# Attention values with the value tile stationary in column halves, and probabilities scaled ahead of the next maximum

## The chip, the cores and the metric

The kernel runs on one core of one Trainium2 chip. The metric is the device time of one execution in microseconds (us), the median of three runs. TensorE (PE in the rows, its weight loads PEld), VectorE (DVE), ScalarE (ACT), GpSimd (POOL) and SyncE (SP) each work through a queue of their own in order and meet at semaphores.

## The reference, cut to what matters

The program is two blocks of two layers on 512 tokens of width 1024. The change is in the attention of the second block: eight heads of 64 features with three kinds of keys (compressed, selected, windowed), each weighted by a gate, eight "fox" heads with a forget bias, and four heads of 128 features against 256 memory rows.

```python
def _masked_softmax(s, mask):
    s = jnp.where(mask, s.astype(jnp.float32), -jnp.inf)
    m = jnp.max(s, axis=-1, keepdims=True)
    m = jnp.where(jnp.isfinite(m), m, 0.0)
    e = jnp.exp(s - m)
    d = jnp.sum(e, axis=-1, keepdims=True)
    return e / jnp.where(d > 0.0, d, 1.0)
...
    o = g[..., 0, :] * to_bthd(o_c) + g[..., 1, :] * to_bthd(o_s) + g[..., 2, :] * to_bthd(o_w)
...
        o_a = o_a * jax.nn.silu(nsa_silu)
        o_b = _fox(fox_qkv, fox_f, fox_q_norm[l], fox_k_norm[l], fox_f_bias[l]) * jax.nn.silu(fox_silu)
        o_m = _memory_xattn(mem_q, mem_kv, mem_q_norm[l], mem_k_norm[l]) * jax.nn.silu(mem_silu)
```

With 512 tokens the 16 best blocks of 64 are never fewer than all blocks, so "selected" attends to every earlier token, as "windowed" and "fox" do.

## The kernel before, in words

Attention of a layer is a hand-written software pipeline of 128 tasks (`tasks_of`, L2028), one per step. A task is one kind of attention for one head (`j`, 0 or 1, of the pair `n`) and one tile `i` of 128 queries: `cmp` (both heads, 32 keys each), `sel`, `win` and `fox` (128 times (i+1) keys), `mem` (256 keys). The outer loop is over four pairs `n`; inside, the query tiles go two by two, (0, 3) and then (1, 2), their tasks alternating. A pair `n` takes 32 steps (`CHUNK`), called a round below: 4 rounds a layer, 8 in all.

A task passes these stations, each engine working some steps behind the first:

- TensorE, step `now`: the logits (`pe_logits`, L2097) into one of banks 0 to 2, once the exponential of three tasks ago has left that bank.
- VectorE, step `now`: the maximum (L2241), and its negative times the scale (L2255), the bias.
- ScalarE, step `now`: the exponential from the bank to `at_p` with its sum (L2172).
- VectorE, step `now + 2`: the sum's reciprocal (L2249), and for `sel` and `win` the product with the gate (L2266). In the queue these stand around the bias of the newer task.
- TensorE, step `now + 2`: `at_p` turned, 128 by 128 at a time, into bank 3 or 4 (`pe_turn`, L2133); ScalarE copies it to `at_pt` (L2161).
- TensorE, step `now + 4`: probabilities times values (`pe_output`, L2148) into bank 5 or 6, with the turned probabilities stationary (128 by 128) and the values moving (64 or 128 columns): rows are tokens.
- VectorE, step `now + 5`: the store (`dve_store`, L2306, ops L2317, L2321, L2323) scales the output by the factor and adds it into `o_rows`, and so frees the bank.

Within a step TensorE issues logits, values, turn, in this order. Three times a round it also computes a gate projection of 24 matmuls of 512 columns (`GATES`, L421 to L423) into bank 7, whose weights GpSimd splits (L2497, L2501) as soon as the projection before has freed the buffer. When a pair is done, TensorE turns its three `o_rows` back to features (`pe_back`, L2094, 12 transposes, steps 5, 7 and 9 of the next round), and VectorE multiplies them by the gate activation (`dve_back`, L2298). At the end of a layer six units of the merge projection stand between the last steps (`TAIL_MERGE`).

All matmuls on values are fp32, which the compiler issues as two passes.

## Time and profile before

| | |
|---|---|
| three runs | 2957.57, 2959.70, 2959.77 us; median 2959.7 |
| the profiled execution | 2957.38 us, span 2955.9 us |
| TensorE busy | 2913.9 us, 99% of the span |
| VectorE, ScalarE, GpSimd busy | 1511.9, 838.7, 1934.9 us |
| granted TensorE clock, mean | 0.999 |
| attention of block two | from about 1775 us to 2005 us, and again in the second layer |

Busy times are sums over an engine's records; a matmul's record lasts to its modelled end, so the pace of a stream is read from the starts of successive records, and a busy TensorE can still lose time. In a timeline, successive records of one line and shape are merged (x8) and the duration runs from the first start to the last end. "128\*64" is the part of the array that a matmul uses, rows by columns.

### The profile page before, as it was taken

The page shows a single profiled execution, that of the slowest core. Times are in us where ns is not written, and L with a number is a line of the kernel's source. Part 1 is how long each engine was busy: PE and PEld are TensorE (multiplying, and loading weights), DVE is VectorE, ACT ScalarE, POOL GpSimd, SP SyncE. Part 2 cuts the span into 40 slices and gives each one's busy share as a digit, 9 for nine tenths or more (in the row PEclk, how much of TensorE's full clock was granted, in tenths as well). Part 3 has the DMA queues.
Part 4 walks back from the last instruction along what each step waited for, and adds up shares of the span by engine and source line. Part 5 has one row for each costly group of instructions (what it writes and reads, how often), then busy time and mean ns, then how long its engine had stood idle before and what let it go on. Part 6 is the DMA issues. An engine that isn't in the chain of part 4 may idle for free.

```text
span 2955.9 us, 41384 instructions
## 1 busy us (share of the span) xinstructions
PE 2913.9 (99%) x15096; PEld 2451.5 (83%) x15096; DVE 1511.9 (51%) x3195; ACT 838.7 (28%) x1963; POOL 1934.9 (65%) x2192
## 2 busy tenths in 40 slices
PE   9999999999999999999999999999999999999999
PEld 8888888888888878888888888888888888888887
DVE  3444345577711775777124736663234654673332
ACT  1221223322211533222012226562102214563110
POOL 6656554899977788999775861226778673213776
PEclk9999999999999999999999999999999999999999
DMA  4222221222222222222323320112233331111222
GB/s 147 82 90 82 88 86 59 79 100 93 100 96 90 79 86 75 97 100 99 107 86 129 107 86 30 37 37 72 100 114 114 104 100 61 37 36 44 93 94 92
DMA packets 71497, 251.99 MB, mean 85 GB/s; under 512 B 8576, under 2 KB 9600, under 8 KB 70528
## 3 DMA queue, kind: packets, MB, share of 16 engines
q1 hardware_dynamic: 66976, 234.91, 23.8%
q10 hardware_dynamic: 4320, 14.42, 1.3%
q8 instruction: 123, 2.02, 0.3%
q14 instruction: 78, 0.64, 0.1%
HBM read 239.87 MB, written 2.10 MB: 82 GB/s over the span
## 4 chain that ended last, share of the span: by engine, by line
PE 91%; DVE 4%; POOL 2%; issue 2%; ACT 1%; DMA 0%; DVEq 0%; ACTq 0%; SPq 0%; POOLq 0%
PE bank L421 24%; PE bank L423 24%; PE bank L422 24%; PE bank L2148 4%; PE bank L2133 2%; POOL w_lo L2501 1%; PE bank L461 1%; PE bank L448 1%; PE bank L453 1%; PE bank L1537 1%; PE bank L449 1%; PE bank L2114 1%; DVE at_st L2241 1%; POOL w_hi L2497 1%; PE bank L1833 0%
## 5 line engine op out<-in xcount | busy, mean ns | idle before, releaser
L2501 POOL TENSOR_TENSOR w_lo<-w_raw,w_hi 128x256 fp32r<-128x256 f32 x1728 | 1401.0, 841 | 36.1
L2497 POOL TENSOR_SCALAR w_hi<-w_raw 128x1024 fp32r<-128x1024 f32 x432 | 491.3, 1137 | 954.2 <-PE bank L423 859.7
L421 PE MATMUL bank<-in_hi,w_hi 128*128 128x512 f32 x1408 | 554.7, 394 | 0.7 <-POOL w_lo L2501 0.7
L423 PE MATMUL bank<-in_hi,w_lo 128*128 128x512 f32 x1408 | 548.9, 390 | 0.0
L422 PE MATMUL bank<-in_lo,w_hi 128*128 128x512 f32 x1408 | 548.4, 390 | 0.0
L421 PE MATMUL bank<-z_hi,w_hi 128*128 128x512 f32 x976 | 391.9, 402 | 0.0
L423 PE MATMUL bank<-z_hi,w_lo 128*128 128x512 f32 x976 | 381.0, 390 | 0.0
L422 PE MATMUL bank<-z_lo,w_hi 128*128 128x512 f32 x976 | 380.2, 390 | 0.0
L423 PEld LDWEIGHTS bank<-in_hi,w_lo 128*128 128x128 f32 x1408 | 264.3, 188 | 55.4
L421 PEld LDWEIGHTS bank<-in_hi,w_hi 128*128 128x128 f32 x1408 | 264.6, 188 | 53.8 <-issue 1.1
L422 PEld LDWEIGHTS bank<-in_lo,w_hi 128*128 128x128 f32 x1408 | 264.7, 188 | 52.7
L423 PEld LDWEIGHTS bank<-z_hi,w_lo 128*128 128x128 f32 x976 | 183.2, 188 | 39.2
L422 PEld LDWEIGHTS bank<-z_lo,w_hi 128*128 128x128 f32 x976 | 183.6, 188 | 38.7 <-issue 2.9
L421 PEld LDWEIGHTS bank<-z_hi,w_hi 128*128 128x128 f32 x976 | 183.5, 188 | 38.3 <-issue 2.9
L2241 DVE TENSOR_REDUCE at_st<-bank 128x1 f32<-128x256 f32 (+4 forms) x256 | 113.3, 442 | 144.2 <-PE bank L2116 70.7
L2161 ACT ACTIVATE at_pt<-bank 128x256 f32<-128x256 f32 (+3 forms) x256 | 104.3, 407 | 169.8 <-PE bank L2133 167.7
L421 PE MATMUL bank<-ffn_hidden_hi,w_hi 128*128 128x512 f32 x384 | 149.7, 390 | 0.0
L423 PE MATMUL bank<-ffn_hidden_hi,w_lo 128*128 128x512 f32 x384 | 149.5, 389 | 0.0
L422 PE MATMUL bank<-ffn_hidden_lo,w_hi 128*128 128x512 f32 x384 | 149.5, 389 | 0.0
L683 DVE TENSOR_TENSOR out_squares<-out_squares,square 128x512 f32<-128x512 f32 x28 | 28.7, 1024 | 230.7 <-ACT square L674 230.5
L1188 DVE TENSOR_TENSOR ffn_raw<-bank,factor_wide 128x512 f32<-128x512 f32 x96 | 65.4, 684 | 116.2 <-PE bank L423 107.7
L2403 DVE TENSOR_TENSOR merge_g<-bank,z_factor_wide 128x512 f32<-128x512 f32 x48 | 32.2, 686 | 140.5 <-PE bank L423 140.5
(459 smaller groups left out, 5136.9 us busy)
## 6 DMA issues: line engine op xcount, KB each, us to landing
w_raw<-in_units SPq DMA_DIRECT2D x434, 512.0 KB, 3.4
o_all<-in_cmp_w ACTq DMA_DIRECT2D x4, 1024.0 KB, 5.8
x_res<-in_x ACTq DMA_DIRECT2D x4, 512.0 KB, 7.9
bias<-in_bias ACTq DMA_DIRECT2D x8, 256.0 KB, 2.6
mem_in<-in_mem ACTq DMA_DIRECT2D x2, 1024.0 KB, 7.8
nsa_q_hi<-nsa_q_hi SPq DMA_DIRECT2D x16, 128.0 KB, 2.3
nsa_q_lo<-nsa_q_lo SPq DMA_DIRECT2D x16, 128.0 KB, 2.3
out<-x_res ACTq DMA_DIRECT2D x4, 512.0 KB, 2.6
```

Source lines behind the costliest of these rows:

```text
L421: pe.matmul(out, hi[:, w], rh, start=start and n == 0, stop=False)
L422: pe.matmul(out, hi[:, w], rl, start=False, stop=False)
L423: last = pe.matmul(out, lo[:, w], rh, start=False, stop=stop and n == len(tiles) - 1)
L448: pe.matmul(out, c.w_hi[(first + u) % SLOTS][:, w], hi[:, k, :], start=k == 0, stop=False)
L1188: c.s.evicted.on(dve.tensor_tensor(c.raw[half][:, :], c.bank[2 * (n % 3) + half][:, :], z.wide, ALU.mult), ("up", layer, n, half))
L2133: m = pe.matmul(b[:, s * P:s * P + P], p[:, s * P:s * P + P], c.ident[:, :], is_transpose=True)
L2148: m = pe.matmul(o, pt[:, s * P:s * P + P], v, start=s == 0, stop=s == len(values) - 1)
L2161: c.s.turned_out.on(act.activation(c.at_pt[t.index % 3][:, 0:t.keys], c.bank[3 + t.index % 2][:, 0:t.keys], ACT.Copy), t.t)
L2241: dmax = step.on(dve.reduce_max(st[:, 0:t.heads], logits, AX_X))
L2403: c.s.evicted.on(dve.tensor_tensor(g[j], c.bank[j][:, :], z.wide, ALU.mult), ("merge", layer, i, j))
L2497: d = c.s.unit_hi.on(pool.tensor_scalar(c.w_hi[s][:, :], c.w_raw[s][:, :], 1.0, 0.0, ALU.mult, ALU.add))
L2501: last = pool.tensor_tensor(c.w_lo[s][:, w], c.w_raw[s][:, w], c.w_hi[s][:, w].bitcast(F32), ALU.subtract)
```

## The change

Values of `sel`, `win` and `fox` are computed for both heads of the pair together, in the step of the second head: the values (128 keys by 64 features) are stationary and the turned probabilities (128 keys by 128 queries) move. Head 0 writes partitions 0 to 63 of the bank and head 1 partitions 64 to 127, so the two stand in different column halves of the array. Outputs come out by feature: all of `cmp`, `sel` and `win` of two query tiles accumulate in bank 5, `fox` and `mem` in bank 6. ScalarE copies a bank once per two tiles and kind to `o_cols` (six copies a round), and the turn back to features and the stores go. Since the factor of a query now varies along the moving side, the probabilities are scaled instead, by VectorE, in place, in the step of the reciprocal; reciprocal and scaling now stand ahead of the newer task's maximum. The heads are ordered kind by kind; turn follows after 3 steps, values after 5, with 4 buffers of `at_p` and 5 of `at_pt`.

```diff
+P_RING, PT_RING = 4, 5
...
+TILE_PAIRS = ((0, 3), (1, 2))
+SIDE_BY_SIDE = ("sel", "win", "fox")
...
-        out = [Task(layer, n, i, 0, "cmp")] + [Task(layer, n, i, j, kind) for j in range(2) for kind in ("sel", "win")]
-        return out + [Task(layer, n, i, j, "fox") for j in range(2)] + [Task(layer, n, i, 0, "mem")]
+        out = [Task(layer, n, pair, i, 0, "cmp")] + [Task(layer, n, pair, i, j, kind) for kind in ("sel", "win", "fox") for j in range(2)]
+        return out + [Task(layer, n, pair, i, 0, "mem")]
...
+TURN_AFTER, VALUES_AFTER = 3, 5
+COLUMNS_OUT = {15: [("nsa", 0)], 5: [("fox", 1), ("mem", 1)]}
...
+def with_values(c, tasks, t):
+
+    return tasks[t.index + 2] if t.kind in SIDE_BY_SIDE and t.j == 0 else t
...
-        if n and step in BACK:
-            pe_back(pe, c, layer, n - 1, BACK[step], 6 if now == TASKS + 7 else 7)
...
     b, p = c.bank[u], probabilities(c, t)
-    pe.wait_ge(*c.s.exponentials[t.t])
+    pe.wait_ge(*c.s.scaled[t.t])
...
+    if with_values(c, tasks, t) is not t:
+        return
+    u = 6 if t.kind in ("fox", "mem") else 5
+    cols = out_columns(t)
...
-    pe_free(pe, c, u)
-    for s, v in enumerate(values):
-        m = pe.matmul(o, pt[:, s * P:s * P + P], v, start=s == 0, stop=s == len(values) - 1)
+    first = t.kind in ("cmp", "fox") and t.i == TILE_PAIRS[t.pair][0]
+    if first:
+        pe_free(pe, c, u)
+    if t.kind in SIDE_BY_SIDE:
+        both = [tasks[t.index - 2], t]
+        sides = [values_of(c, x) for x in both]
+        for s in range(t.tiles):
+            for x, side in zip(both, sides):
+                rows = slice(x.j * HD, (x.j + 1) * HD)
+                m = pe.matmul(c.bank[u][rows, cols], side[s], c.at_pt[x.index % PT_RING][:, s * P:s * P + P], start=first and s == 0,
+                              stop=s == t.tiles - 1, skip_group_check=True)
...
+    c.s.columns_out.on(act.activation(c.o_cols[of][:, a:b + 1:b - a, :], src, ACT.Copy), (kind, layer, n, pair))
...
-        if 0 <= now - 5 < TASKS:
-            dve_store(dve, c, tasks[now - 5])
+        if 0 <= now - 2 < TASKS:
+            dve_total(dve, c, tasks[now - 2])
+            dve_scale(dve, c, tasks[now - 2])
...
     o = c.o_all[:, n + 4 * j, :]
-    dve.wait_ge(*c.s.rows_turned["back", layer, n, j])
+    dve.wait_ge(*c.s.columns_out[("nsa", "fox", "mem")[j], layer, n, 1])
...
+    elif t.which is not None:
+        col = 3 * t.n + 12 * t.j + t.which
+        m = dve.tensor_scalar(p[:, 0:t.keys], p[:, 0:t.keys], st[:, 8:9], c.gate[:, t.i, col:col + 1], ALU.mult, ALU.mult)
+    else:
+        m = dve.tensor_scalar(p[:, 0:t.keys], p[:, 0:t.keys], st[:, 8:9], None, ALU.mult)
+    c.s.scaled.on(m, t.t)
```

How the instructions stand, at two places. First TensorE in the second half of the first round, tiles (1, 2), where the `sel` values of the 384-key tile are computed; in these rows the output stands left of the arrow and the two operands right of it, each row is one matmul of the program, and the names in brackets are the semaphores waited for. Before, one head:

```order
L2121 MATMUL bank2<-sel_k_parts1_176,nsa_q_hi1_195 128x384 [waits exponentials_done]
L2122 MATMUL bank2<-sel_k_parts1_176,nsa_q_lo1_180 128x384
L2123 MATMUL bank2<-mask_bf_150,ident_bf_151 128x128
L2148 MATMUL bank6<-sel_v_181,at_pt1_256 128x64 [waits output_stored,turned_copied_out]
L2148 MATMUL bank6<-sel_v_181,at_pt1_256 128x64 x2
L2133 MATMUL bank4<-ident_60,at_p0_252 128x128 [waits turned_copied_out,exponentials_done]
L2133 MATMUL bank4<-ident_60,at_p0_252 128x128 x2
```

Now, both heads in one group (fp32, so two passes for each row):

```order
L2122 MATMUL bank2<-fox_k_247,fox_q_first_264 128x256 [waits vector_step_done,function_applied,output_stored,exponentials_done]
L2123 MATMUL bank2<-fox_rhs_189,fox_base_head_196 128x256
L2124 MATMUL bank2<-mask_bf_150,ident_bf_151 128x128
L2166 MATMUL bank5<-at_pt4_260,sel_v_181 64x128 [waits turned_copied_out]
L2166 MATMUL bank5<-at_pt1_257,sel_v_181 64x128
L2166 MATMUL bank5<-at_pt4_260,sel_v_181 64x128
L2166 MATMUL bank5<-at_pt1_257,sel_v_181 64x128
L2166 MATMUL bank5<-at_pt4_260,sel_v_181 64x128
L2166 MATMUL bank5<-at_pt1_257,sel_v_181 64x128
L2141 MATMUL bank4<-ident_60,at_p3_255 128x128 [waits turned_copied_out,probabilities_scaled]
L2141 MATMUL bank4<-ident_60,at_p3_255 128x128 x2
```

The six value matmuls of two heads stand together between full-width logits and full-width transposes, 64 output partitions each, alternating between the two heads' `at_pt`; the wait for a stored output is gone, and the turn waits for scaled probabilities.

Second, VectorE in the second round, at the first fox task of tile 3, whose maximum is taken over 512 logits in bank 1 (outputs stand left of the arrow, a reduction's with the size of the output). Before:

```order
L2317 SCALAR_TENSOR_TENSOR o_rows10_261<-bank5,at_st2_163,o_rows10_261 128x64 [waits output_stored,vector_step_done,values_weighted]
L2241 TENSOR_REDUCE at_st1_162<-bank1 128x1 [waits output_stored,logits_ready]
L2249 RECIPROCAL at_st5_166<-at_st5_166 128x1 [waits exponentials_done]
L2255 TENSOR_SCALAR at_st1_162<-at_st1_162 128x1 [waits vector_step_done]
L2266 TENSOR_SCALAR at_st5_166<-at_st5_166,gate_rows_187 128x1 [waits vector_step_done]
L2303 TENSOR_TENSOR o_lo_167<-o_all_168,mem_o_hi_251 128x512 [waits hi_done]
```

Now:

```order
L2338 RECIPROCAL at_st5_166<-at_st5_166 128x1 [waits exponentials_done]
L2355 TENSOR_SCALAR at_p1_253<-at_p1_253,at_st5_166,gate_rows_187 128x512 [waits vector_step_done]
L2284 TENSOR_REDUCE at_st1_162<-bank1 128x1 [waits probabilities_scaled,logits_ready]
L2290 TENSOR_SCALAR at_st1_162<-at_st1_162 128x1 [waits vector_step_done]
L2328 TENSOR_TENSOR o_lo_167<-o_all_168,mem_o_hi_251 128x512 [waits hi_done]
```

The store ahead of the maximum is gone, and so is the gate product; reciprocal and a scaling of up to 512 elements stand where the store stood, so the maximum comes behind the wait for the exponential of two steps ago.

## Rows read from the trace of the kernel before

**Rows 1.** Chain that ended last, from the page: shares of the span by engine.

```profile
PE 91%; DVE 4%; POOL 2%; issue 2%; ACT 1%; DMA 0%; DVEq 0%; ACTq 0%; SPq 0%; POOLq 0%
```

**Rows 2.** Timeline of GpSimd (us: start, duration), a round's first split and the next's.

```profile
1847.02 1.04 POOL L2497 TENSOR_SCALAR w_hi<-w_raw 128x1024 fp32r<-128x1024 f32 x1 [29.37 <-PE bank L423]
...
1907.36 1.04 POOL L2497 TENSOR_SCALAR w_hi<-w_raw 128x1024 fp32r<-128x1024 f32 x1 [26.60 <-PE bank L423]
```

**Rows 3.** Windows: length, each engine's busy us (instructions), granted clock, DMA share, GB/s.

```profile
1840.00:1900.00 60.00, 57.59 (x400) 49.27 (x400) 39.63 (x167) 36.90 (x114) 12.00 (x15) 1.00 0.12 36
```

**Rows 4.** Timeline of TensorE's matmuls behind a gate projection: start, duration to the last end.

```profile
1906.58 0.39 PE L422 MATMUL bank<-z_lo,w_hi 128*128 128x512 f32 x1
1906.81 0.39 PE L423 MATMUL bank<-z_hi,w_lo 128*128 128x512 f32 x1
...
1908.84 1.06 PE L2148 MATMUL bank<-win_v,at_pt 128*128 128x64 f32 x8
1909.73 0.61 PE L2133 MATMUL bank<-ident,at_p 128*128 128x128 f32 x4
1910.18 0.60 PE L2109 MATMUL bank<-mem_k,mem_q 128*128 128x256 f32 x2
1910.61 0.33 PE L2148 MATMUL bank<-fox_v,at_pt 128*128 128x64 f32 x2
```

**Rows 5.** Timeline around two small tiles: matmuls out of one, weight loads into one.

```profile
1634.43 0.22 PE L1863 MATMUL bank<-both_layers_cols,cmp_hidden 128*64 128x64 f32 x1
...
1634.80 0.28 PE L422 MATMUL bank<-mem_lo,w_hi 128*128 128x256 f32 x1
1634.92 0.28 PE L423 MATMUL bank<-mem_hi,w_lo 128*128 128x256 f32 x1
...
1578.31 0.19 PEld L1537 LDWEIGHTS bank<-consts,ep_sq 128*128 128x128 f32 x1
1578.52 0.19 PEld L1565 LDWEIGHTS bank<-ident,gate_cols_and_forget 32*128 32x128 f32 x2
```

**Rows 6.** Groups of VectorE: of the whole span, then of 1840 to 1900 by shape.

```profile
L2317 DVE SCALAR_TENSOR_TENSOR o_rows<-bank,at_st,o_rows 128x64 f32<-128x64 f32 x128 | 35.5, 277 | 0.3
...
L2323 DVE TENSOR_SCALAR o_rows<-bank,at_st 128x64 f32<-128x64 f32 (+1 forms) x96 | 29.1, 303 | 38.8 <-PE bank L2148 38.5
...
L2266 DVE TENSOR_SCALAR at_st<-at_st,gate_rows 128x1 f32<-128x1 f32 x128 | 26.4, 206 | 0.0
...
L2249 DVE RECIPROCAL at_st<-at_st 128x1 f32<-128x1 f32 x27 | 4.1, 152 | 0.0
L2241 DVE TENSOR_REDUCE at_st<-bank 128x1 f32<-128x512 f32 x6 | 4.1, 685 | 0.3 <-PE bank L2116 0.2
L2255 DVE TENSOR_SCALAR at_st<-at_st,nsa_minus 128x1 f32<-128x1 f32 x16 | 3.4, 213 | 0.0
```

**Rows 7.** Timeline: block one's scalings on VectorE, beside a GpSimd split and alone.

```profile
110.16 1.48 POOL L2501 TENSOR_TENSOR w_lo<-w_raw,w_hi 128x256 fp32r<-128x256 f32 x2
...
110.18 0.85 DVE L994 TENSOR_SCALAR logit<-logit,share 128x256 f32<-128x256 f32 x1
...
492.37 0.29 DVE L993 TENSOR_SCALAR logit<-logit,near_share 128x128 f32<-128x128 f32 x1
...
492.58 0.35 DVE L994 TENSOR_SCALAR logit<-logit,share 128x256 f32<-128x256 f32 x1
```

**Rows 8.** Groups of ScalarE by shape, 1840 to 1900.

```profile
L2161 ACT ACTIVATE at_pt<-bank 128x256 f32<-128x256 f32 x10 | 3.8, 379 | 5.6 <-PE bank L2133 5.6
...
L2172 ACT ACTIVATION_READ_ACCUMULATOR at_p<-bank,at_st,nsa_scale 128x1 f32 x16 | 3.2, 200 | 0.0
L2172 ACT ACTIVATE at_p<-bank,at_st,nsa_scale 128x512 f32<-128x512 f32 x4 | 3.1, 777 | 0.1
```

**Rows 9.** Waits of TensorE's matmuls, 1775 to 2750: us, times, longest.

```profile
PE bank L2148 <- DVE o_rows L2323: 7.1, 14, 0.8
PE bank L2148 <- DVE o_rows L2321: 5.1, 12, 0.5
```

More of the change, by code:

```diff
@@ L2086, in pe_attend @@
             pe_merge_unit(pe, c, layer, z, 0, 5)
-def pe_back(pe, c, layer, n, j, b):
-    pe.wait_ge(*c.s.stored["rows", layer, n, j])
-    pe_free(pe, c, b)
-    for i in range(TT):
-        m = pe.matmul(c.bank[b][:, i * P:i * P + P], c.o_rows[n % 2][j][:, i, :], c.ident[:, :], is_transpose=True)
-    c.s.rows_turned.on(m, ("back", layer, n, j))
-    c.free[b] = c.s.gated["back", layer, n, j]
 def pe_logits(pe, c, t):
@@ L2145, in pe_output @@
     pe.wait_ge(*c.s.turned_out[t.t])
-    pe_free(pe, c, u)
-    for s, v in enumerate(values):
-        m = pe.matmul(o, pt[:, s * P:s * P + P], v, start=s == 0, stop=s == len(values) - 1)
+    first = t.kind in ("cmp", "fox") and t.i == TILE_PAIRS[t.pair][0]
[10 more added lines that the diff above has]
+    else:
+        for s, v in enumerate(values_of(c, t)):
+            m = pe.matmul(c.bank[u][:, cols], v, c.at_pt[t.index % PT_RING][:, s * P:s * P + P], start=first and s == 0,
+                          stop=s == t.tiles - 1, skip_group_check=True)
     c.s.weighted.on(m, t.t)
-    c.free[u] = c.s.stored[t.t]
+    if t.i == TILE_PAIRS[t.pair][1] and t.kind in ("win", "mem"):
+        c.free[u] = c.s.columns_out["nsa" if t.kind == "win" else "mem", t.layer, t.n, t.pair]
 def act_attend(act, c, layer):
@@ L2174, in act_attend @@
             c.s.exponentials.on(m, t.t)
+        p, step = divmod(now, CHUNK // 2)
+        if step in COLUMNS_OUT:
+            for kind, pairs_ago in COLUMNS_OUT[step]:
+                if 0 <= p - pairs_ago < 8:
+                    act_columns_out(act, c, layer, kind, *divmod(p - pairs_ago, 2))
         n, step = divmod(now, CHUNK)
@@ L2279, in dve_attend @@
         if n and r in BACK:
-            dve_back(dve, c, layer, n - 1, BACK[r], 6 if now == TASKS + 7 else 7)
+            dve_back(dve, c, layer, n - 1, BACK[r])
 def dve_silu_half(dve, c, layer, z, n, j):
@@ L2303, in dve_back_lo, with dve_total @@
     c.s.lo_done.on(dve.tensor_tensor(c.o_lo[:, n + 4 * j, :], c.o_all[:, n + 4 * j, :], c.o_hi[j][:, n, :].bitcast(F32), ALU.subtract), ("back", layer, n, j))
-def dve_store(dve, c, t):
-    st, o = c.at_st[t.index % 6], c.bank[5 + t.index % 2][:, 0:t.width]
-    kind = {"fox": 1, "mem": 2}.get(t.kind, 0)
-    out = c.o_rows[t.n % 2][kind][:, t.i, t.j * HD:t.j * HD + t.width]
-    factor = st[:, 8:9] if t.which is None else st[:, 10:11]
-    dve.wait_ge(*c.s.weighted[t.t])
-    dve.wait_ge(*c.s.dve_step["factor", t.t])
-    if t.n >= 2 and t.kind in ("cmp", "fox", "mem"):
-        dve.wait_ge(*c.s.rows_turned["back", t.layer, t.n - 2, kind])
-    if t.kind in ("sel", "win"):
-        dve.wait_ge(*c.s.stored[t.t - 2])
-        m = dve.scalar_tensor_tensor(out, o, factor, out, ALU.mult, ALU.add)
-    elif t.kind == "cmp":
-        def heads(ap):
-            return ap.rearrange("p (g d) -> p g d", d=HD)
-        m = dve.tensor_tensor(heads(out), heads(o), st[:, 10:12].unsqueeze(2).to_broadcast([P, 2, HD]), ALU.mult)
-    else:
-        m = dve.tensor_scalar(out, o, factor, None, ALU.mult)
-    d = c.s.stored.on(m, t.t)
-    c.s.stored.value["rows", t.layer, t.n, kind] = d[1]
+def dve_total(dve, c, t):
+    st, step = c.at_st[t.index % 6], c.s.dve_step
+    dve.wait_ge(*c.s.exponentials[t.t])
+    if t.kind == "cmp":
+        step.on(dve.tensor_scalar(st[:, 6:8], st[:, 4:6], 0.5, None, ALU.max), ("total", t.t))
+    else:
+        step.on(dve.reciprocal(st[:, 8:9], st[:, 4:5]), ("total", t.t))
@@ new lines, in dve_scale @@
+def dve_scale(dve, c, t):
+    st, p = c.at_st[t.index % 6], probabilities(c, t)
+    dve.wait_ge(*c.s.dve_step["total", t.t])
+    if t.kind == "cmp":
+        step = c.s.dve_step
+        heads = p[:, 0:2 * NCP].rearrange("p (g n) -> p g n", n=NCP)[:, :, 0:NC]
+        d = step.on(dve.reciprocal(st[:, 8:10], st[:, 6:8]))
+        dve.wait_ge(*d)
+        d = step.on(dve.tensor_tensor(st[:, 10:12], st[:, 8:10], c.gate[:, t.i, 3 * t.n:3 * t.n + 13:12], ALU.mult))
+        dve.wait_ge(*d)
+        m = dve.tensor_tensor(heads, heads, st[:, 10:12].unsqueeze(2).to_broadcast([P, 2, NC]), ALU.mult)
+    elif t.which is not None:
+        col = 3 * t.n + 12 * t.j + t.which
+        m = dve.tensor_scalar(p[:, 0:t.keys], p[:, 0:t.keys], st[:, 8:9], c.gate[:, t.i, col:col + 1], ALU.mult, ALU.mult)
+    else:
+        m = dve.tensor_scalar(p[:, 0:t.keys], p[:, 0:t.keys], st[:, 8:9], None, ALU.mult)
+    c.s.scaled.on(m, t.t)
```

84 lines of the change are left out of this document (38 added, 46 removed).

## Prediction

> **What bounds the kernel now.** First the chain of waits [rows 1]: TensorE is 91% of it, so only what shortens TensorE's stream shortens the kernel. Then the timeline and the windows of the stage that the change touches, attention of block two: 8 rounds (one pair of heads each, 32 steps; 4 rounds per layer). GpSimd's first weight split of a round returns after 60.3 us [rows 2], so a round takes that. In 60 us of it TensorE is busy 57.6, VectorE 39.6, ScalarE 36.9 and GpSimd 12.0, at a granted clock of 1.00 [rows 3], the 2.4 GHz level. TensorE is the bound, with 2.4 us of idleness. The timeline of TensorE gives its pace [rows 4]: a gate pass of 512 columns 0.23 us; the 8 value passes of a 512-key task (two for each of 4 key tiles, as fp32 takes two) from 1908.84 to 1909.73, 0.111 each though they stream only 64 columns; 4 transposes from there to 1910.18, 0.112; two fp32 passes of 256 columns from 1910.18 to 1910.61, 0.215. So a pass costs the larger of its weight load (128 columns, 0.11) and its stream (fp32: 0.108 for 128 columns).
>
> **The change part by part, per round.** TensorE:
> - Turning the outputs back goes: 12 transposes by 0.112 = -1.3 us.
> - The old `sel`, `win` and `fox` values go: 60 matmuls, 120 passes by 0.111 [rows 4] = -13.4 us. They become 120 passes with 64 stationary and 128 moving columns. Alone each is bound by its stream, 0.108. The two heads of a pair use different column halves, so their streams may overlap. The order is head 0 pass 1, pass 2, head 1 pass 1, pass 2: pass 2 of one head can run beside pass 1 of the other, so two passes take 0.108, and a group of s key tiles (2s+1) by 0.108. A round has 12 groups with 30 key tiles: 72 by 0.108 = +7.8 us. No row here has two streams at once. Bounds: 7.8 if all overlap, 13.0 (120 by 0.108) if none do. I take 7.8, because the halves share neither weights nor output partitions; the other end is the first rival.
> - `mem` and `cmp` values swap operands at full width: load 0.11 before, stream 0.108 now, nothing.
> - Each group stands between logits or transposes of full width (the first order above), so the tile shape changes 24 times a round. The nearest rows are two small-tile matmuls ahead of attention [rows 5]. Going out of 64 columns, the last matmul began at 1634.43 and the next stream at 1634.68 (the one behind it at 1634.80, less the 0.12 to the one after): 0.25 instead of 0.11, so 0.14 lost. Going into a 32-row tile, the load came 0.21 after the last one (1578.31 to 1578.52) instead of 0.11: 0.10 lost. A stream of 128 columns takes about 0.05 longer to finish. Bounds 0.10 to 0.20; I take 0.14, the row whose tile is the one used here: 24 by 0.14 = +3.4 us (2.4 to 4.8).
>
> TensorE's sum: -1.3 - 13.4 + 7.8 + 3.4 = -3.5 us.
>
> The Trainium skill's "TensorE: Matmul & The Clock Gate", Part 3, says that matmuls on different column tiles run together, about 4 ns apart, but start and end in order; no row here shows it. By it the values would come to the 7.8 above, without it to 13.0.
>
> VectorE: the stores and gate multiplications go, 35.5 + 29.1 + 26.4 us [rows 6] and 32 `cmp` stores at about 0.3: 100 us over 8 rounds, -12.5. Scalings come. Block one has the nearest ones, 0.29 for 128 and 0.35 for 256 elements [rows 7], which continued give 0.40 and 0.46 for 384 and 512: 6 by 1.50, 4 `mem` by 0.35, 4 `cmp` by about 0.25: +11.4. With two factors in one pass they may run at the pace of the maximum (0.69 at 512 [rows 6]); that would add 2 us. VectorE's total hardly moves, but its order does: a scaling now stands ahead of the next maximum (the second order above). Over two steps the maximum, bias, exponential, sum read-out, reciprocal and scaling form a loop: 0.69 + 0.21 + 0.78 + 0.20 + 0.15 + 0.46 = 2.5 us for 512 keys [rows 6, 8]. TensorE's average step pair, 57.6 less the gates' 72 by 0.23 and the 1.3, takes 39.7 / 16 = 2.5 now and (39.7 - 13.4 + 11.2) / 16 = 2.3 afterwards. So in the four `sel` and `win` pairs with 512 keys VectorE and ScalarE would set the pace, by 0.2 each: +0.8; with 384 keys the loop is 0.3 shorter. Against that, TensorE's waits for VectorE's stores end, 7.1 + 5.1 us [rows 9], -1.5 a round, since the value banks are now freed by one copy per tile pair. And scalings that meet GpSimd's splits run longer (second rival, 4.4 us at most); a quarter of that, +1.1. Net +0.5 (-1.5 to +2.5).
>
> ScalarE: six output copies of 256 columns by 0.38 [rows 8] = 2.3 us on 36.9 of 60, each consumed two or more steps later: nothing, as long as ScalarE stays below TensorE. Turn and values each come a step later; the rings of four and five buffers pay for it, and at a layer's end the merge units cover the later step. No DMA is added or moved; SP's and GpSimd's queues keep their order.
>
> Sum: -3.5 + 0.5 = -3.0 us a round, 8 rounds: **-24 us**. The profiled execution took 2957.4 us (span 2955.9), 2.3 below the median of the three runs, 2959.7, and at the low end of their spread. 2957.4 - 24 = 2933.4; I give 2934. The forecast's own range is 2917 to 2951 (-5 to -0.8 a round). A measurement of this kernel can tell some 0.2% (6 us) from no change.
>
> **The rivals.**
> 1. *The halves do not overlap*, so the change doesn't do what it says: the values cost 13.0 instead of 7.8, TensorE's sum is +1.7 a round, 8 by 1.7 = +14: 2971, slower. For it: the fp32 streams run at half the column rate of the gate's (0.215 for 256 against 0.23 for 512), and a matmul's two passes must follow one another, so overlap needs exact alternation. Against: nothing is shared but the moving port. It decides from the point at which less than two fifths of the 5.2 us are saved (1.7 + 0.5 of 5.2).
> 2. *VectorE becomes the bound.* A 256-element scaling took 0.35 alone and 0.85 beside a GpSimd weight split [rows 7]: 0.5 more. In attention GpSimd works in three bursts of 4 us a round [rows 2, 3], each just behind a gate projection, when VectorE has a backlog; some nine scalings would fall into them: 4.4 us. With the loop's 0.8 all on the path: 5.2 - 3.5 = +1.7 a round, 2971; with half of the 4.4, 2953. I put it at 2961. Against: VectorE has 20 us of idleness in 60.
> 3. *Changing the tile shape is free* where loads ahead hide it: -3.5 - 3.4 + 0.5 = -6.4 a round, 2906. Against it: both places of rows 5.
>
> The Trainium skill's "SBUF — State Buffer" says of the port pair that VectorE and GpSimd share that it is locked for a whole instruction while the other engine fully blocks. The 0.35 and 0.85 agree with it. By this rule the 4.4 us apply whenever a scaling meets a split.
>
> **How the numbers follow.** Forecast 50%, rival one 27%, two 15%, three 8%. Faster by over 0.2%: 48 of the forecast's 50, 8 of rival three, 1 of two: 0.57. Slower: 23 from rival one, 6 from two: 0.29. The rest, 0.14, is no change. The range 2910 to 2974 takes in the forecast's own range, both ends of rival two, and rival one with 3 us above it; half of rival three and a few parts in a hundred of rival one stay outside.
>
> **What would show it.** Right: value matmuls of tile 128*64 whose starts come in pairs, 8 of a group of two key tiles within about 0.6 us; some 0.1 to 0.2 us lost between a group and the next full-width stream; TensorE's waits for `o_rows` gone; a round of about 57 us. Wrong: starts 0.11 apart without overlap (rival one); TensorE waiting for scaled probabilities or logits banks by 3 us or more a round, with scalings of 0.8 us and more (rival two); no time lost around a group (rival three). A round of 60 us with TensorE less busy would show that TensorE's sum held and the +0.5 did not.

## The result, and the profile after

The changed kernel takes 2977.1 us (median of 4 runs, 2976.8 to 2978.0), the kernel before in the same session 2958.6: ratio 1.0063, 95% interval 1.0051 to 1.0076. It is slower by 18.4 us, where 24 us less was forecast, and 3 us above the range. The profiled execution took 2976.8 us (span 2975.3). Of the runs below, one execution of e6_max_first_room, the profiled one, took 4115.6 us at a mean granted clock of 0.65, and its ratio leaves it out.

The chain that ended last, from the page of the changed kernel (shares of the span), against [rows 1]:

```profile
PE 86%; DVE 7%; issue 3%; ACT 2%; POOL 2%; DMA 0%; ACTq 0%; SPq 0%; POOLq 0%; DVEq 0%
```

TensorE gave up 5 points of the chain and VectorE took 3. Now the windows of the changed kernel: four rounds, two of each layer, measured from gate projection to gate projection, and the eight `sel` and `win` steps of the query tiles 0 and 3 (128 and 512 keys in turn) by TensorE's logits. Columns as in [rows 3].

```profile
1845.53:1907.97 62.44, 55.32 (x392) 41.58 (x390) 44.64 (x149) 37.84 (x117) 11.85 (x15) 1.00 0.12 35
1907.97:1970.50 62.53, 56.34 (x389) 42.26 (x390) 45.39 (x154) 38.83 (x120) 11.83 (x15) 0.97 0.12 35
2556.34:2620.56 64.22, 57.91 (x392) 43.42 (x390) 45.44 (x152) 39.03 (x121) 11.83 (x15) 0.95 0.11 34
2620.56:2685.07 64.51, 57.68 (x392) 43.27 (x390) 45.45 (x152) 39.00 (x121) 11.83 (x15) 0.95 0.12 34
1892.34:1904.47 12.13, 9.04 (x69) 6.64 (x69) 10.79 (x40) 10.31 (x35) 0.00 (x0) 1.00 0.01 2
```

The same stretch in the windows of the kernel before, and its first such round of the second layer:

```profile
1887.17:1898.42 11.25, 10.75 (x88) 9.34 (x87) 10.66 (x47) 10.30 (x33) 0.00 (x0) 1.00 0.01 2
2543.68:2604.02 60.34, 57.94 (x403) 49.50 (x402) 40.21 (x172) 36.90 (x114) 12.00 (x15) 1.00 0.12 36
```

A round took 60.3 us [rows 2]. At a granted clock of 1.00 it takes 62.4 now, 2.1 more. The two rounds of the second layer, at a mean of 0.95, take 64.2 and 64.5; the same four windows of the kernel before all stand at 1.00 and at 60.3 or 60.4. So two things make up the loss: waits, and the clock. Against 62.4, the two rounds at 0.95 alone put the clock's part at some 4 us of the 18, an estimate; the first rounds of the layers, at 0.95 and 0.98, have none at 1.00 beside them.

In the round at 1.00 TensorE is busy for 55.3 us of 62.4, where it was 57.6 of 60 [rows 3]: it has less to do and stands still longer. VectorE is busy for 44.6 us instead of 39.6. In the stretch, TensorE's busy time fell from 10.75 to 9.04 us (its turns back to features are gone from it), and still it takes 0.9 us longer. Before, TensorE and VectorE were both nearly full there, with ScalarE at 10.30 us not far behind; now VectorE is the fullest.

What TensorE waits for is told by the view of one line, L2141, the transposes of the probabilities, in the changed kernel:

```profile
its engine sat idle before it (us, times) until:
  DVE at_p L2355: 66.7, 115
  DVE at_p L2357: 27.2, 56
```

They wait until VectorE has scaled the probabilities (L2355 with two factors, L2357 with one). This view adds up the idle time ahead of weight loads and ahead of matmuls, so its 94 us count some time twice, and so do the counts at one line in the experiments below; they compare runs with each other. Ahead of the matmuls alone, as in [rows 9], it is 34 us over 8 rounds:

```profile
PE bank L2141 <- DVE at_p L2355: 24.1, 45, 1.1
PE bank L2141 <- DVE at_p L2357: 9.6, 20, 0.7
```

The waits for `o_rows` [rows 9] are gone, as forecast.

The values themselves went better than forecast. TensorE's timeline of the changed kernel, one group of four key tiles with both heads:

```profile
1904.83 0.22 PE L2124 MATMUL bank<-mask_bf,ident_bf 128*128 128x128 bf16 x1
1904.97 1.09 PE L2166 MATMUL bank<-at_pt,sel_v 128*64 128x128 f32 x16
1906.00 0.44 PE L2141 MATMUL bank<-ident,at_p 128*128 128x128 f32 x2
```

16 passes stand between 1904.97 and 1906.00: 1.03 us with the shape change behind them, where 16 by 0.111 [rows 4] were 1.78. Single records show the passes of the two heads starting 7 ns apart and a new pair every 0.109 us, the second pair 0.160 behind the first. So a group takes 2s by 0.109 and 0.05 for its first pair, not (2s+1). The Trainium skill's "TensorE: Matmul & The Clock Gate", Part 3, says that matmuls on different column tiles run side by side, about 4 ns apart; the trace agrees, with 7 ns and for fp32 as well. The shape change shows as 0.10 us on top of 0.109 behind the last pair (1905.789 to 1905.999) and 0.09 ahead of the first (0.15 from L2124, a 0.06 us pass). With the 0.05 that is 0.24 a group, 2.9 us a round, against 3.4 forecast.

### The profile page after: what moved, and what is told of

The parts are those of the page before. It is cut to its first block, busy times and chain, and to the rows that moved or that the text cites. A ratio compares the mean times of both kernels' runs of the same rounds, so it can differ in the third digit from the quotient of the medians.

```text
span 2975.3 us, 40654 instructions
## 1 busy us (share of the span) xinstructions
PE 2905.5 (98%) x15000; PEld 2398.5 (81%) x15000; DVE 1556.5 (52%) x3067; ACT 853.8 (29%) x2011; POOL 1938.0 (65%) x2192
## 4 chain that ended last, share of the span: by engine, by line
PE 86%; DVE 7%; issue 3%; ACT 2%; POOL 2%; DMA 0%; ACTq 0%; SPq 0%; POOLq 0%; DVEq 0%
PE bank L424 24%; PE bank L426 24%; PE bank L425 24%; DVE at_st L2284 2%; POOL w_lo L2534 1%; PE bank L464 1%; PE bank L451 1%; PE bank L456 1%; PE bank L2141 1%; PE bank L1540 1%; PE bank L2166 1%; PE bank L452 1%; DVE at_st L2290 1%; PE bank L1836 1%; POOL w_hi L2530 0%
## 5 line engine op out<-in xcount | busy, mean ns | idle before, releaser
L2284 DVE TENSOR_REDUCE at_st<-bank 128x1 f32<-128x256 f32 (+4 forms) x256 | 113.0, 441 | 107.2 <-PE bank L2124 55.6
L2141 PE MATMUL bank<-ident,at_p 128*128 128x128 f32 x544 | 110.5, 301 | 40.0 <-DVE at_p L2355 24.1
L686 DVE TENSOR_TENSOR out_squares<-out_squares,square 128x512 f32<-128x512 f32 x28 | 28.9, 1030 | 229.0 <-ACT square L677 228.8
```

Source lines behind the costliest of these rows:

```text
L2141: m = pe.matmul(b[:, s * P:s * P + P], p[:, s * P:s * P + P], c.ident[:, :], is_transpose=True)
L2284: dmax = step.on(dve.reduce_max(st[:, 0:t.heads], logits, AX_X))
```

## The experiments

Each is measured against the kernel before in its own session (median 2957.3 to 2959.8), and the ratio is to that.

| run | edit to the changed kernel | us | ratio (95%) |
|---|---|---|---|
| changed kernel | none | 2977.1 | 1.0063 (1.0051 to 1.0076) |
| e1_max_first | VectorE's old order | 2979.1 | 1.0068 (1.0054 to 1.0081) |
| e2_no_scaling | scalings left out | 2932.6 | 0.9911 (0.9897 to 0.9924) |
| e3_more_room | turn and values one step later | 2968.6 | 1.0038 (1.0025 to 1.0050) |
| e4_heads_in_turn | head 0, then head 1 | 2982.2 | 1.0079 (1.0065 to 1.0093) |
| e5_pool | scalings on GpSimd | 2989.5 | 1.0106 (1.0092 to 1.0120) |
| e6_max_first_room | e1 and e3 together | 2944.2 | 0.9954 (0.9940 to 0.9967) |
| e7_pool_room | e5 and e3 together | 2961.4 | 1.0008 (0.9999 to 1.0017) |
| e8_one_factor | no branch gate in `sel`, `win` | 2975.2 | 1.0050 (1.0036 to 1.0064) |
| e9_scale_later | e3, scaling of three steps earlier | 2978.7 | 1.0062 (1.0049 to 1.0076) |
| e10_max_first_room | e6 again | 2946.7 | 0.9956 (0.9943 to 0.9970) |
| e11_pool_max_first | e1, e3, e5, two-operation form | 2936.8 | 0.9923 (0.9910 to 0.9935) |
| e12_apart | e9, reciprocal a step ahead | 2959.6 | 1.0004 (0.9995 to 1.0013) |
| e13_apart_more_room | e12, turn five steps later | 2957.0 | 0.9994 (0.9985 to 1.0003) |
| e14_before_side_by_side | kernel before, VectorE's order | 2966.5 | 1.0031 (1.0019 to 1.0042) |

**Is it the scalings?** (e2_no_scaling)

```diff
-        step.on(dve.reciprocal(st[:, 8:9], st[:, 4:5]), ("total", t.t))
+        m = dve.reciprocal(st[:, 8:9], st[:, 4:5])
+    c.s.scaled.on(m, t.t)
...
 def dve_scale(dve, c, t):
+    pass
```

> The scalings of the probabilities are left out (the output is neither normalised nor weighted by the branch gates); the turn waits for the reciprocal only. Theory VectorE (the scalings on VectorE, by their time or by their lateness, cost all of the loss): TensorE's own saving of 4 to 6 us a round is seen, the time is 2910 to 2930, and the waits at the turn fall from 67 + 27 us to under 20. Rival TensorE (the new tile shapes and the slower clock are the loss, the scalings are covered): above 2955, with the waits gone and PE's busy time unchanged.

2932.6 us. A round in its windows:

```profile
1836.76:1893.94 57.18, 54.14 (x391) 41.47 (x390) 31.74 (x113) 37.49 (x120) 11.52 (x15) 1.00 0.12 38
```

57.2 us, 3.2 less than before, and 2932.6 lies 2.6 above the first theory's range, far below the rival's: the new values are worth about what the prediction gave them, and all of the loss, 5.3 us a round, hangs on the scalings. The waits did not fall below 20: TensorE still sat 28.9 us before L2141 until the reciprocal, so the turn is tight even without scalings.

**Is it TensorE's time?** (e4_heads_in_turn)

```diff
-        for s in range(t.tiles):
-            for x, side in zip(both, sides):
+        for x, side in zip(both, sides):
+            for s in range(t.tiles):
```

> The value passes of a group go through all key tiles of the first head and then through those of the second, so that neighbouring passes use the same column half. If passes overlap only between the halves, a pass now costs 0.215 instead of 0.109 us, some 52 passes a round, +5.5 us of TensorE a round. Theory TensorE bound: all of it shows, +35 to +45 us (3012 to 3022). Theory VectorE: in the stretches where TensorE waits 10 us a round for scaled probabilities most of it is covered, +5 to +25 us (2982 to 3002). If passes don't overlap by halves but for another reason: no change, 2977.

2982.2 us. TensorE's timeline, a group as above:

```profile
1903.83 1.58 PE L2166 MATMUL bank<-at_pt,sel_v 128*64 128x128 f32 x16
```

Its first and last passes start 1.31 us apart (1903.825 to 1905.134), where they did 0.82: the second head still begins beside the first one's fifth pass, so more than half of the overlap was lost, not all of it. 0.49 us for four key tiles is 3.7 us a round for 30, 29 us in all. The time rose by 5, which the intervals hardly tell from nothing. A round at a clock of 1.00 took 63.3 us against 62.4: by that, some three quarters of this TensorE work are covered by something else.

**Order and room, one by one and together** (e1_max_first, e3_more_room, e6_max_first_room)

```diff
-        if 0 <= now - 2 < TASKS:
-            dve_total(dve, c, tasks[now - 2])
-            dve_scale(dve, c, tasks[now - 2])
...
             dmax = step.on(dve.reduce_max(st[:, 0:t.heads], logits, AX_X))
+        if 0 <= now - 2 < TASKS:
+            dve_total(dve, c, tasks[now - 2])
...
             c.s.maximum.on(m, t.t)
+        if 0 <= now - 2 < TASKS:
+            dve_scale(dve, c, tasks[now - 2])
```

> VectorE goes back to the order of the kernel before in a step (maximum, reciprocal of two steps earlier, bias, and the scaling last); all else is as in the changed kernel. Theory order (the scaling ahead of the next maximum delays the exponential, and that is the loss): the time falls below the changed kernel's 2977 to 2955 or less, and the waits for scaled probabilities at the turn shrink. Theory latency (from a step's exponentials to its turn there is too little room, whichever comes first): the scaling now ends later for the turn of the same step, TensorE waits there at least as long as now, and the time is 2975 to 2990. Theory throughput (VectorE is full in the sel and win stretches): within 8 us of the changed kernel, since the same work is done; the reciprocal again lies between the maximum and its bias, which is worth 0.08 us a step at most, 18 us in all 224 steps if all of it counted.

The second edit, alone in e3_more_room and with the first in e6_max_first_room (even steps have at most 256 keys, so that the rings fit):

```diff
-P_RING, PT_RING = 4, 5
+P_RING, PT_RING = 6, 6
...
-        self.at_p = [a.take(f"at_p{j}", [P, T]) for j in range(P_RING)]
-        self.at_pt = [a.take(f"at_pt{j}", [P, T]) for j in range(PT_RING)]
+        self.at_p = [a.take(f"at_p{j}", [P, T if j % 2 else M]) for j in range(P_RING)]
+        self.at_pt = [a.take(f"at_pt{j}", [P, T if j % 2 else M]) for j in range(PT_RING)]
...
-TURN_AFTER, VALUES_AFTER = 3, 5
-COLUMNS_OUT = {15: [("nsa", 0)], 5: [("fox", 1), ("mem", 1)]}
+TURN_AFTER, VALUES_AFTER = 4, 6
+COLUMNS_OUT = {0: [("nsa", 1)], 6: [("fox", 1), ("mem", 1)]}
```

> Turn and values come one step later (4 and 6 steps after the logits), with rings of six tiles whose even slots are 256 columns wide, so that they fit. VectorE does the same work in the same order. Theory latency (the loop logits, maximum, bias, exponential, reciprocal, scaling, turn is too long for its steps): the waits at the turn go from 67 + 27 us to under 30, a round falls from 62.45 to 58 or less, the time to 2920 to 2945. Theory throughput (VectorE's chain itself, 10.79 us of 12.13 busy, is what sets the pace of the sel and win stretches): 2960 to 2980, and TensorE waits for the maximum and the exponential (at the logits' bank) or still at the turn.

> VectorE's order of the kernel before (maximum, reciprocal, bias, scaling last) together with the later turn and values and rings of six. Theory order (with room at the turn, the scaling ahead of the maximum is what holds up the exponentials, for which TensorE's logits waited 34 times, 16.6 us in e3_more_room's chain): 2945 to 2960, those waits gone. Theory work (the stretches hold as much VectorE work as TensorE work, in whichever order): within 6 us of e3_more_room's 2968.6.

Alone the order gives nothing (2979.1): the scaling now ends last in its step, and the turn waits for it instead (144 us counted at L2141, where the changed kernel has 104). Alone the room gives 8.5 us (2968.6), less than half of the loss. In e3_more_room the waits at the turn are nearly gone, and TensorE waits one place earlier, at the `sel` and `win` logits (L2129), for banks that the exponentials free:

```profile
  ACT at_p L2196: 44.8, 84
```

Of these, 16.6 us stand ahead of the matmuls. So more room mostly moved the wait. Together the two take 2944.2 us, faster than both kernels. Its repetition, e10_max_first_room, gave 2946.7 and this round in the windows:

> The same kernel as e6_max_first_room, for a profile beside its times: 2944 again; the waits of the sel and win logits for exponentials (16.6 us in e3_more_room's chain) under 5, the waits at the turn for scaled probabilities between those of e3_more_room and those of the changed kernel.

```profile
1841.85:1900.15 58.30, 55.73 (x391) 41.52 (x389) 40.53 (x149) 37.43 (x120) 12.13 (x15) 1.00 0.12 37
```

58.3 us, with VectorE busy for 40.5 instead of 44.6: the same instructions, 4 us less. TensorE's waits at L2129 fell to 3.9 us, and those at the turn for VectorE to 19.0 + 11.8 + 8.8.

**Which property of the order costs: two theories** (e9_scale_later, e12_apart)

My first theory was a loop: exponentials, reciprocal, scaling, maximum of two steps later, exponentials again. e9_scale_later breaks it, since the scaling ahead of the maximum then belongs to three steps earlier (both edits on e3_more_room):

```diff
-        if 0 <= now - 2 < TASKS:
-            dve_total(dve, c, tasks[now - 2])
-            dve_scale(dve, c, tasks[now - 2])
+        if 0 <= now - 3 < TASKS:
+            dve_total(dve, c, tasks[now - 3])
+            dve_scale(dve, c, tasks[now - 3])
```

> e3_more_room with one number changed: VectorE scales, still ahead of the next maximum, the probabilities of three steps earlier instead of two. The amount of VectorE work and its order in a step stay; a turn again follows its scaling by one step, as in the changed kernel. What goes is one dependency: the maximum of a step no longer stands behind the exponentials of two steps earlier. Theory loop (exponentials, reciprocal, scaling, maximum of two steps later, bias, exponentials: a ring in which no engine is full but whose members wait for each other; it sets the pace in e3_more_room): 2940 to 2952, as e6_max_first_room with its 2944. Theory delay (a maximum that comes after a scaling is later by that scaling's 0.35 to 0.55 us, dependency or not): within 6 us of e3_more_room's 2968.6. In between: both.

2978.7: the loop theory fell, and the delay theory's range, which ends at 2974.6, was missed too. Without the dependency but with a turn as tight as in the changed kernel it is no faster than that. What the loop theory overlooked is in VectorE's timeline of the changed kernel, two steps of the stretch above:

```profile
1899.80 0.16 DVE L2338 RECIPROCAL at_st<-at_st 128x1 f32<-128x1 f32 x1
1899.99 0.34 DVE L2355 TENSOR_SCALAR at_p<-at_p,at_st,gate_rows 128x128 f32<-128x128 f32 x1
1900.26 0.28 DVE L2284 TENSOR_REDUCE at_st<-bank 128x1 f32<-128x128 f32 x1
1900.57 0.21 DVE L2290 TENSOR_SCALAR at_st<-at_st,nsa_minus 128x1 f32<-128x1 f32 x1
1900.70 0.15 DVE L2338 RECIPROCAL at_st<-at_st 128x1 f32<-128x1 f32 x1
1900.89 0.55 DVE L2355 TENSOR_SCALAR at_p<-at_p,at_st,gate_rows 128x512 f32<-128x512 f32 x1
1901.36 0.68 DVE L2284 TENSOR_REDUCE at_st<-bank 128x1 f32<-128x512 f32 x1
1902.07 0.21 DVE L2290 TENSOR_SCALAR at_st<-at_st,nsa_minus 128x1 f32<-128x1 f32 x1
```

The bias (L2290) starts 0.71 after a maximum of 0.68, the scaling 0.19 after a reciprocal of 0.15: each waits for its neighbour. The maximum starts 0.47 after a scaling of 0.55, which it does not need. Over the stage the former stand 36 ns apart and the latter overlap by 83. In the kernel before, the reciprocal stood between maximum and bias. e12_apart puts it back there, and takes the scaling's reciprocal one step ahead (the edit to e9_scale_later):

```diff
-        if 0 <= now - 3 < TASKS:
-            dve_total(dve, c, tasks[now - 3])
+        if 0 <= now - 3 < TASKS:
             dve_scale(dve, c, tasks[now - 3])
...
             dmax = step.on(dve.reduce_max(st[:, 0:t.heads], logits, AX_X))
+        if 0 <= now - 2 < TASKS:
+            dve_total(dve, c, tasks[now - 2])
```

> As e9_scale_later (the scaling of three steps earlier stands ahead of the maximum, turn one step after it), but the reciprocal that it needs is taken a step before, between the maximum and its bias. So no VectorE instruction follows the one that it waits for: in e9_scale_later's rows such neighbours stand 36 ns apart (maximum to bias 35, reciprocal to scaling 37), and neighbours that don't depend on each other overlap by 83 ns; two such places a step, some 0.2 us a step, 6 us of VectorE a round. The work, the scaling ahead of the maximum and the distance to the turn stay. Theory hand-overs (the changed order put VectorE's dependent instructions side by side, and in the stretches where VectorE is the pace that is what the order costs): 2940 to 2955, as e6_max_first_room. Theory delay (a scaling ahead of the maximum is what costs): within 8 us of e9_scale_later's 2978.7.

2959.6 us, 17 to 19 less (ratio 1.0004 against 1.0062), between the ranges of the two theories: hand-overs cost much, but not all. A little of it is the clock, as e9_scale_later's second layer stands at 0.95. Rounds at 0.97, e9_scale_later and then e12_apart:

```profile
1847.60:1910.70 63.10, 56.49 (x392) 42.37 (x390) 45.43 (x153) 38.51 (x120) 11.73 (x15) 0.97 0.12 34
1842.92:1903.96 61.04, 56.73 (x389) 42.05 (x390) 42.30 (x153) 38.05 (x120) 11.72 (x15) 0.97 0.12 36
```

2.1 us a round, some 16 for eight. VectorE's timeline of e12_apart, two steps of the same sizes (L2356, L2283, L2339, L2291 are the changed kernel's L2355, L2284, L2338, L2290):

```profile
1897.68 0.54 DVE L2356 TENSOR_SCALAR at_p<-at_p,at_st,gate_rows 128x512 f32<-128x512 f32 x1
1898.14 0.28 DVE L2283 TENSOR_REDUCE at_st<-bank 128x1 f32<-128x128 f32 x1
1898.34 0.15 DVE L2339 RECIPROCAL at_st<-at_st 128x1 f32<-128x1 f32 x1
1898.45 0.21 DVE L2291 TENSOR_SCALAR at_st<-at_st,nsa_minus 128x1 f32<-128x1 f32 x1
1898.59 0.34 DVE L2356 TENSOR_SCALAR at_p<-at_p,at_st,gate_rows 128x128 f32<-128x128 f32 x1
1898.84 0.69 DVE L2283 TENSOR_REDUCE at_st<-bank 128x1 f32<-128x512 f32 x1
1899.44 0.15 DVE L2339 RECIPROCAL at_st<-at_st 128x1 f32<-128x1 f32 x1
1899.56 0.21 DVE L2291 TENSOR_SCALAR at_st<-at_st,nsa_minus 128x1 f32<-128x1 f32 x1
```

With 0.13 for the last bias, the two steps take VectorE 2.01 us here (1897.68 to 1899.69) and 2.40 in the changed kernel (1899.80 to 1902.20), for the same eight instructions.

**The rest of the order's price** (e13_apart_more_room, e14_before_side_by_side)

```diff
-TURN_AFTER, VALUES_AFTER = 4, 6
-COLUMNS_OUT = {0: [("nsa", 1)], 6: [("fox", 1), ("mem", 1)]}
+TURN_AFTER, VALUES_AFTER = 5, 7
+COLUMNS_OUT = {1: [("nsa", 1)], 6: [("fox", 1), ("mem", 1)]}
```

The edit is to e12_apart.

> e12_apart with the turn five and the values seven steps after the logits, on the same rings. The scaling still stands ahead of the next maximum; only the room between it and its turn grows to two steps. Theory room (what is left in e12_apart against e6_max_first_room's 2944 is the waits for scaled probabilities at the turn, 54 + 10 + 12 us of idle time): 2940 to 2950, those waits under 25 us in all. Theory delay (the maximum behind the scaling is late by 0.35 to 0.55 us, and the exponentials with it): within 5 us of e12_apart's 2959.6, and TensorE waits for exponentials at the logits instead, as in e3_more_room (45 us).

2957.0. The waits at the turn fell to 18 us as the theory of room asked, but the time came out as the theory of delay said; TensorE's wait at the `sel` and `win` logits (L2129) grew from 4.6 to:

```profile
  ACT at_p L2196: 18.7, 33
```

The time hides two things that nearly cancel. Its rounds did become shorter:

```profile
1841.26:1900.31 59.05, 55.56 (x387) 41.77 (x390) 40.85 (x148) 37.33 (x118) 12.02 (x15) 1.00 0.12 37
1900.31:1960.85 60.54, 56.87 (x387) 42.16 (x390) 43.86 (x159) 38.65 (x124) 12.02 (x15) 0.97 0.12 36
```

At 0.97 that is 0.5 us less than in e12_apart. From the first layer's last gate projection to the second layer's first, though, it takes 491.0 us where e12_apart takes 487.3, and behind the last one 1.8 us more. Against e10_max_first_room, whose maximum comes first, a round at 1.00 is 0.75 us longer (59.05 and 58.30), some 6 us in all: so much of the 10 to 13 us between the two goes with the maximum behind the scaling at most, as the longer pipeline's other waits were not separated from it.

e14_before_side_by_side moves, in the kernel before, the reciprocal and the branch factor ahead of the maximum (`dve_attend`, L2243 to L2266), and nothing else:

```diff
+        if 0 <= now - 2 < TASKS:
...
+                d = step.on(dve.reciprocal(sa[:, 8:9], sa[:, 4:5]), ("factor", a.t))
...
+                step.on(dve.tensor_scalar(sa[:, 10:11], sa[:, 8:9], c.gate[:, a.i, col:col + 1], None, ALU.mult), ("factor", a.t))
         if now < TASKS:
...
             dmax = step.on(dve.reduce_max(st[:, 0:t.heads], logits, AX_X))
```

> The kernel before, with only VectorE's order in a step changed: reciprocal and branch factor of two steps earlier first, then maximum and bias, so that dependent instructions stand side by side as in the changed kernel; no scaling, no other change. If the hand-overs cost by themselves, wherever VectorE is busy for 10.66 of 11.25 us as in the sel and win stretches of that kernel: 2966 to 2985. If they cost only in the changed kernel, where the scalings have filled VectorE, or behind a turn with no room: 2957 to 2962.

2966.5, ratio 1.0031, at the low end of the first range: the order costs there too, with no scaling at all. VectorE's waits for exponentials ahead of the maximum are 1.6 us in all, so they are not the cause; that the maximum now stands behind two small instructions was not separated from the hand-overs. A round of its windows:

```profile
1842.98:1903.83 60.85, 58.21 (x403) 49.54 (x402) 42.05 (x169) 36.93 (x115) 12.03 (x15) 1.00 0.12 36
```

VectorE 42.05 us of 60.85, against 39.63 of 60 [rows 3].

**The scalings' size** (e8_one_factor, e5_pool, e7_pool_room, e11_pool_max_first)

```diff
-        m = dve.tensor_scalar(p[:, 0:t.keys], p[:, 0:t.keys], st[:, 8:9], c.gate[:, t.i, col:col + 1], ALU.mult, ALU.mult)
+        m = dve.tensor_scalar(p[:, 0:t.keys], p[:, 0:t.keys], st[:, 8:9], None, ALU.mult)
```

> The changed kernel with the scaling of the sel and win steps by the reciprocal alone (the branch gates of these two branches are left out of the output). By the rows 0.085 us less in each of 128 scalings, 10.9 us in all of VectorE's time. If VectorE's time sets the pace of these stretches, 7 to 11 us less than 2977; if the lateness of the scaling at the turn is hidden in half of the steps, about 5; if VectorE is covered, nothing.

2975.2. The second factor is 0.06 us, not 0.085 (286 instead of 346 ns for 128 elements), 7.7 us of VectorE in all; the time fell by 2 to 4 us, but the two intervals overlap, so its share on the path stays open.

In e5_pool and e7_pool_room `dve_scale` keeps the compressed branch's factor only, and GpSimd scales, between the pieces of its weight splits:

```diff
+def pool_scale(pool, c, t):
...
+        m = pool.tensor_scalar(p[:, 0:t.keys], p[:, 0:t.keys], st[:, 8:9], c.gate[:, t.i, col:col + 1], ALU.mult, ALU.mult)
...
+        m = pool.tensor_scalar(p[:, 0:t.keys], p[:, 0:t.keys], st[:, 8:9], None, ALU.mult)
...
+    for now in range(TASKS + 4):
+        if 0 <= now - 2 < TASKS:
+            pool_scale(pool, c, tasks[now - 2])
...
+            if now < TASKS:
+                next(pieces, None)
```

> All scalings of probabilities go from VectorE to GpSimd (VectorE keeps totals, reciprocals and the two small steps of the compressed branch's factor); during the attention GpSimd's weight splits are cut into five pieces, one a step, between its scalings. Rings and steps are those of the changed kernel. Estimate from GpSimd's own rows (128x1024 in 1.14 us): 0.25 to 0.65 us a scaling, some 14 us a round beside 12 us of splits, so GpSimd has room. Theory VectorE's work (the sum of VectorE's serial operations sets the pace of the sel and win stretches): without 14 us a round VectorE no longer does, 2935 to 2955. Theory lateness (a scaling must only be early enough for its turn): GpSimd scales later than VectorE did, by the semaphore's way and by up to 1.1 us behind a piece of a split, and the time stays at 2965 to 2990, with TensorE waiting at the turn for at_p from GpSimd.

> As e5_pool, with turn and values one step later and the rings of six. Theory VectorE's work: both the lateness and the work are gone, 2925 to 2945, near the kernel without scalings (2933), so faster than both kernels. Rival (what is left in e3_more_room, 34 waits of the sel and win logits for exponentials, has another source than the scalings on VectorE: the rings, ScalarE, or the reciprocal, maximum and bias by themselves): 2955 to 2970 as there.

2989.5 and 2961.4: in the first, lateness at the turn decides, as the second theory said. The second fell into its rival's range, but for a reason that neither theory had, and that holds for the first as well: of 146 us counted at the turn in e5_pool, 87 stand behind the same instruction. GpSimd's groups by shape in e7_pool_room:

```profile
L2362 POOL TENSOR_SCALAR at_p<-at_p,at_st 128x256 f32<-128x256 f32 x48 | 44.2, 925 | 9.5 <-DVE at_st L2338 9.5
...
L2360 POOL TENSOR_SCALAR at_p<-at_p,at_st,gate_rows 128x256 f32<-128x256 f32 x32 | 17.7, 553 | 11.5 <-DVE at_st L2338 10.5
```

The scaling with one operation (L2362, `fox` and `mem`) takes longer than that with two. e11_pool_max_first adds a multiplication by one, and VectorE's maximum first:

```diff
-        m = pool.tensor_scalar(p[:, 0:t.keys], p[:, 0:t.keys], st[:, 8:9], None, ALU.mult)
+        m = pool.tensor_scalar(p[:, 0:t.keys], p[:, 0:t.keys], st[:, 8:9], 1.0, ALU.mult, ALU.mult)
```

> The scalings on GpSimd as in e7_pool_room, the fox and mem ones written with a second multiplication by one (GpSimd's rows of e7_pool_room: 128x256 in 0.93 us with one operation, in 0.55 us with two), and VectorE's maximum first as in e6_max_first_room, with the later turn and values. Theory loop: no scaling and no exponential stands ahead of a maximum, 2935 to 2945, as fast as e6_max_first_room or faster. Rival (GpSimd's scalings come too late for the turn, 22.8 us of waits in e7_pool_room's chain, and the maximum ahead of the reciprocal makes them later still): 2950 to 2965.

2936.8 us, ratio 0.9923 (0.9910 to 0.9935), the fastest version here that computes all of the reference. What each of the two edits is worth was not separated, and its rounds at a clock of 1.00 (58.4 us) are no shorter than those of e10_max_first_room (58.3). The same shape in e11_pool_max_first:

```profile
L2363 POOL TENSOR_SCALAR at_p<-at_p,at_st 128x256 f32<-128x256 f32 x48 | 24.5, 511 | 9.9 <-DVE at_st L2339 9.7
```

## Why the prediction was wrong

- *TensorE's sum came out better in its parts than forecast.* The halves overlap (rival one is out), 6.5 us instead of 7.8, and the shape changes cost (rival three is out) 2.9 instead of 3.4: -5.3 instead of -3.5. Without the scalings a round takes 3.2 us less than before; that this is close to the forecast -3.0 is in part luck, and where the other 2 us stay was not found.
- *The step that failed is the net of the stalls, "+0.5 (-1.5 to +2.5)".* Its terms add up to +0.4, which changes little. Against e2_no_scaling the scalings cost 5.3 us a round at a clock of 1.00. Its parts:
  - "VectorE's total hardly moves" was wrong. Two rows of the changed kernel's groups, from 1851 to 1913, give 13.3 us for what was forecast as 10.4 without `cmp`:

```profile
L2355 DVE TENSOR_SCALAR at_p<-at_p,at_st,gate_rows 128x256 f32<-128x256 f32 (+3 forms) x16 | 8.4, 527 | 0.6
...
L2357 DVE TENSOR_SCALAR at_p<-at_p,at_st 128x256 f32<-128x256 f32 (+3 forms) x12 | 4.9, 412 | 0.4
```

  - 1.3 us of the difference is the passes themselves: undisturbed, two factors take 0.346, 0.413, 0.480 and 0.546 us for 128 to 512 elements and one 0.288 to 0.486, where 0.29 to 0.46 was carried over from [rows 7] for both; that makes 11.7 us. The other 1.6 us are meetings with GpSimd, for which the prediction had 1.1.
  - The hand-overs were in no term. In the kernel before, the order with them fills VectorE for some 2 us a round more (e14_before_side_by_side), and between e9_scale_later and e12_apart they are some 16 us of the time. In the changed kernel, with its shorter rings, they were not taken out alone.
  - The loop was priced (+0.8), but as a chain of durations beside TensorE's average step pair. The stretch was already nearly full on VectorE before, 10.66 of 11.25 us, of which the back multiplications and splits of the pair before take 2.1; the prediction judged VectorE by its 20 us of idleness in a whole round. That row would have told it.
  - TensorE's clock was in no term. It stood at 1.00 in attention before and at 0.95 in two of the four rounds shown: some 4 us or more of the 18.
- *Rival two was the right family*, VectorE as the bound, but at 15%, priced at 2961 and 2971 at most, and from collisions rather than hand-overs. It was slower than the kernel before at its upper end only, and its mechanism was right only in part.
- *The line that told them apart was named ahead*: a round of 60 us with TensorE less busy. It is 62.4 with TensorE at 55.3.

How the cost of the scalings divides is known along one path, from e9_scale_later (2978.7, near the changed kernel) to e2_no_scaling (2932.6), by rounds at a mean clock of 0.97. The last two of them, e10_max_first_room and e2_no_scaling:

```profile
2598.35:2658.08 59.73, 57.16 (x391) 41.97 (x390) 43.04 (x157) 38.12 (x121) 12.13 (x15) 0.97 0.12 36
2582.23:2640.89 58.66, 55.64 (x392) 42.74 (x390) 31.95 (x114) 37.91 (x123) 11.53 (x15) 0.97 0.12 37
```

The hand-overs are 2.1 us a round (63.1 to 61.0), a step more of room at the turn 0.5 (to 60.5), the maximum ahead of the scaling 0.8 (to 59.7), and the scalings themselves with what is left of their lateness 1.1 (to 58.7). That is 36 us for eight rounds, of 46; the rest lies in rounds at another clock and outside these rounds. Another path may divide it otherwise. The room at the turn counts in full only when the order is right: 8.5 us alone, 35 with the maximum first (2979.1 to 2944.2).

## What to carry to other kernels

An edit that takes work from the busiest engine is worth what the second one lets through: look for the stretch where both are full, with windows of a few steps, and not at idleness over a whole round. When instructions are reordered on an in-order engine, ask of each whether it waits for the one just ahead of it; one independent instruction between them hides most of the hand-over. When a fix only moves a wait to another place, as order and room each did here, try the two together before giving either up.
